# Two blocks of filler products left out at the end of a decoder layer, and the last row turns placed elsewhere

## What was changed

The two blocks of filler products are left out. The turn of the left half is placed inside the last unit, between its first and its second transfer. The sum of the squares of the left half is placed ahead of the turn of the right half, where it stood behind it.

```diff
-WARM, FILL = 13, 6
+WARM = 13
...
             pe.wait_ge(f_ok, NFB)
-            ones_products(FILL)
             by_columns(U_END - 2, f_t, 5, FF // P - 4, False, True, 256)
-            flip_part(5, 0, 7)
-            ones_products(FILL)
             w = w_raw[SLOT[U_END - 1]]
             for kk in range(4):
                 if kk == 0:
                     pe.wait_ge(last_in, 16)
                 if kk == 2:
+                    flip_part(5, 0, 7)
                     arrived(pe, U_END - 1)
                 for i in range(2):
                     c = (2 * kk + i) * 256
                     last = pe.matmul(ps[6][...], f_t[:, FF // P - 4 + kk, :], w[:, c:c + 256], start=False, stop=kk == 3)
             last.then_inc(unit_done, 1)
+            sum_squares(0)
             flip_part(5, 1, 2)
-            sum_squares(0)
             sum_squares(1).then_inc(end_mm, 1)
```

## The program it belongs to

```python
for l in range(DEPTH):
    ...
    x = x + xo @ w_xo[l]
    hf = rms_norm(x, g_ffn[l])
    x = x + (jax.nn.silu(hf @ w_gate[l]) * (hf @ w_up[l])) @ w_down[l]
return rms_norm(x, g_final)      # x * rsqrt(mean(x*x) + EPS) * g
```

## The kernel as it stood

| | before |
|---|---|
| time, median of 3 runs | 248.13 us (246.71 to 248.74) |
| profiled execution, its own time | 247.96 us |
| profiled execution, span of the slowest core | 245.5 us |
| spans of the 8 cores | 240.9 to 245.5 us |
| granted TensorE clock, mean of each core | 0.986 to 0.995 of full speed |
| TensorE matmul busy | 228.0 us (93%) |
| DMA queue of the stream | 89.2% of 16 engines |
| HBM read | 72.89 MB, 298 GB/s over the span |

### One profiled run, no edit

The page is one execution under the profiler, slowest core; times in us unless marked ns, Lnnn a source line. Parts: engine busy times, 40 slices in busy tenths (PEclk is TensorE's granted clock), DMA queues, the critical chain, the costliest instruction groups (busy, mean ns, idle before and its releaser), DMA issues.

```text
span 245.5 us, 3539 instructions; the slowest of 8 cores (240.9 to 245.5 us)
## 1 busy us (share of the span) xinstructions
PE 228.0 (93%) x1458; PEld 156.0 (64%) x1458; DVE 111.6 (45%) x185; ACT 81.1 (33%) x152; POOL 18.7 (8%) x34
## 2 busy tenths in 40 slices
PE   8889799994999999999999999999999999995683
PEld 8889673953888833969687966773333334654553
DVE  2687933416726456699846234304034432500012
ACT  4783328129006044346981031321211111100011
POOL 3000000589200000000000000000000000000000
PEclk9999999999899999999999999999999999999999
DMA  6999999999999145999999999999999999999901
GB/s 153 271 338 344 342 326 341 343 334 342 331 331 331 73 174 191 287 308 367 324 322 330 323 340 340 356 326 350 346 339 348 339 350 338 335 339 315 304 21 43
DMA packets 12255, 73.38 MB, mean 299 GB/s; under 512 B 1488, under 2 KB 2256, under 8 KB 4304
## 3 DMA queue, kind: packets, MB, share of 16 engines
q1 hardware_dynamic: 12096, 73.11, 89.2%
q10 hardware_dynamic: 144, 0.05, 0.2%
HBM read 72.89 MB, written 0.26 MB: 298 GB/s over the span
## 4 chain that ended last, share of the span: by engine, by line
PE 62%; DMA 25%; ACT 3%; issue 3%; SPq 3%; DVE 3%; DVEq 0%; ACTq 0%
DMA w_raw<-stream 25%; PE ps L371 18%; PE ps L344 7%; PE ps L345 7%; PE ps L346 7%; PE ps L382 7%; ACT w_hi L751 1%; PE ps L620 1%; PE ps L579 1%; PE ps L413 1%; PE ps L574 1%; PE ps L552 1%; PE ps L612 1%; PE ps L435 1%; SPq L318 1%
## 5 line engine op out<-in xcount | busy, mean ns | idle before, releaser
L371 PE MATMUL ps<-w_raw,h_f 128*64 128x512 f32 (+1 forms) x192 | 39.4, 561 | 0.0
L968 DVE TENSOR_TENSOR w_lo<-w_raw,w_hi 128x336 fp32r<-128x336 f32 (+2 forms) x16 | 21.3, 1329 | 18.8 <-ACT w_hi L751 18.8
L371 PEld LDWEIGHTS ps<-w_raw,h_f 128*64 128x64 f32 x192 | 13.1, 137 | 21.7 <-issue 20.1
L344 PE MATMUL ps<-w_hi,h_hi 128*128 128x336 f32 x64 | 20.8, 325 | 2.8 <-DVE c_raw L998 1.5
L382 PE MATMUL ps<-w_raw,f_t 128*64 128x256 f32 x144 | 16.8, 382 | 4.9 <-DMA w_raw<-stream 4.8
L346 PE MATMUL ps<-w_hi,h_lo 128*128 128x336 f32 x64 | 20.3, 317 | 0.0
L345 PE MATMUL ps<-w_lo,h_hi 128*128 128x336 f32 x64 | 20.2, 316 | 0.0
L751 ACT ACTIVATE w_hi<-w_raw 128x336 fp32r<-128x336 f32 (+2 forms) x16 | 17.9, 1116 | 7.1 <-issue 3.9
L382 PEld LDWEIGHTS ps<-w_raw,f_t 128*64 128x64 f32 x144 | 10.7, 137 | 10.6 <-issue 6.8
L344 PE MATMUL ps<-h_hi,w_hi 128*128 128x512 f32 x32 | 13.5, 422 | 3.3 <-DVE w_lo L968 3.3
L862 ACT ACTIVATE act_row<-ps 128x256 f32<-128x256 f32 x8 | 3.1, 385 | 38.3 <-PE ps L371 21.2
(11 more groups left out here) (240 smaller groups left out, 419.0 us busy)
## 6 DMA issues: line engine op xcount, KB each, us to landing
w_raw<-stream SPq DMA_DIRECT2D x61, 1024.0 KB, 17.1
w_raw<-stream SPq DMA_DIRECT2D x2, 672.0 KB, 20.7
x_t<-x SPq DMA_DIRECT2D x4, 256.0 KB, 5.3
x_t<-x SPq DMA_DIRECT2D x2, 512.0 KB, 9.1
mem_t<-mem SPq DMA_DIRECT2D x1, 1024.0 KB, 29.6
w_raw<-stream SPq DMA_DIRECT2D x2, 512.0 KB, 31.8
w_raw<-stream SPq DMA_DIRECT2D x1, 768.0 KB, 26.3
w_raw<-stream SPq DMA_DIRECT2D x4, 168.0 KB, 5.7
```

The lines of the kernel that those rows point to most:

```text
L344: pe.matmul(acc, l_hi, r_hi, start=start, stop=False)
L371: last = pe.matmul(ps[bank][i * OWN:(i + 1) * OWN, 0:n], acts[:, k_first + kk, :], w[:, c:c + n], start=start and kk == 0, stop=stop and k ...
L968: dve.tensor_tensor(w_lo[SLOT[u]][:, part], w_raw[SLOT[u]][:, part], fl(w_hi[HI_SLOT[s]][:, part]), ALU.subtract).then_inc(lo_ok, 1)
```

## Timing with the edit

Run time went down by 0.72%.

The kernel with the change takes 246.87 us against 248.67 us before (medians of all 20 runs of each). The ratio is 0.9928, with a 95% interval of 0.9901 to 0.9955: 1.8 us less, between 1.1 and 2.5. In some executions of either kernel some cores of a die run at a lower clock and the time is 12 to 26 us longer; such executions are left out of all ratios and means here.

What follows compares the result with a forecast made beforehand. The stream's landing, then TensorE's program-order chain, bind the end. The chain falls from 8.47 to 5.8 us, up to 2.65 less; with part of a wait staying, 1.8 us off gives 246.3 us, range 244.7 to 248.0.

Steps and rivals of the forecast that it cites:

- up to 2.65 us: End of TensorE's chain, from the end of the last unit but two: 8.47 us before, 5.8 with the change and all data there.
- a wait that stays: Ahead of the last unit but one: its transfer lands at about 231.7 to 232.5, so 0.5 to 1.3 us of waiting remain.
- second block of filler products: Filler on TensorE ahead of the last unit: 1.34 us of the chain, gone with the change.
- first block: Filler on TensorE ahead of the last unit but one: 1.53 us, of which 0.5 to 1.3 cover a wait that stays.
- the moved turn: Left half's turn inside the last unit: its row is copied while that unit's first half runs, removing 0.46 us of waiting.
- the sum of squares ahead of the last turn: Left half's sum, 1.12 us on the chain, costs about 0.65 since it replaces a 0.46 wait; hidden behind VectorE and ScalarE before.
- the wait for the row: After the last unit, ahead of the last turn: 0.46 us before, its place taken by the moved sum of squares.
- the strongest way to the other side: Without filler TensorE's granted clock falls, the 5.8 us about double, the kernel ends near 251 us; held unlikely, slower overall 0.08.

## Review

### Why the prediction was right, and which terms were off

The forecast was 246.3 us, 1.8 below before, from a chain on TensorE that would shorten by up to 2.65 us less a wait that stays. The kernel is 1.8 us faster (ratio 0.9928, 0.9901 to 0.9955).

**The main cause is the second block of filler products.** It stood on TensorE's chain between the turn of the left half and the last unit, when all data of that unit had landed. The prediction took 1.34 us for it from the chain; with that block alone left out, the last unit started without a wait for the stream, and the time from the start of the last unit but one to the issue of the first store, the tail, fell from 10.27 to 8.93 us on all eight cores: 1.34 us.

**The first block stood mostly in a wait, as argued.** The prediction estimated that it covers 0.5 to 1.3 of its 1.53 us. With it left out alone, each core waited 1.11 to 2.38 us for the transfer in its place, and the stretch from one unit to the next was 3.61 us on the mean of the cores against 3.44 before; over all five traces of kernels without this block, it was 3.25. That would be 0.2 us from it, but the only other trace with the block, that with the second block alone left out, has 3.85. The waits themselves give a steadier estimate: in these five traces 38 of 40 cores waited in its place, 1.34 us on the mean, and a block of 1.53 us would have outlasted those waits by 0.29 on the mean. So 0.2 to 0.3 us came from it, and it covered 1.2 to 1.3: the upper end of the estimate. How long a transfer still takes could not be seen before, since on six of eight cores the filler was over later than the landing.

**The moves were mis-sized, with the wrong sign in the sum.** The prediction let the moved turn gain 0.46 us and the sum of squares ahead of the last turn cost 0.65, 0.2 lost in all. With both blocks out and nothing moved the tail is 8.93 us, with the whole change 8.74, and with the sum alone put back 8.38: the turn inside the last unit gains 0.55, the sum costs 0.36, and 0.19 are won. The prediction counted all of the sum's 1.12 us less the wait for the row; in the traces the sum starts before the products of the last unit have ended, and the turn before those of the sum have, so that from the start of the last unit's second half to that of the turn it is 1.98 us with the sum ahead and 1.57 without, where the turn waits 0.48 us for its row. It still is a loss: behind the last turn the sum is hidden, because VectorE and ScalarE work on the right half there.

**The clock did not fall for want of filler.** That was the strongest way to the other side (near 251 us). With the whole change the stream ended on the slowest core with TensorE busy for 1.34 of 3 us, and the granted clock stayed at 1.00 up to the window with the last sum of squares, which took 1.12 us as before. The clock went to its lower level on single cores after waits of 2.03 to 2.76 us for a transfer, with the second block alone left out as well, where the first stood right behind the unit that had waited, and on one core of the kernel before, with both blocks in the program, where two units then took 5.36 us. So the filler did not prevent it. Waits of 2.38 and 2.48 us on other cores left it at 1.00.

**One part was not in the prediction at all.** Device time less the longest span is 1.73 us on the mean with the change and its variants, and 2.32 in 16 executions before. These 0.6 us are no work of TensorE's chain. With the first block alone left out, where the traces show no shorter chain, the time fell by 0.9 us (0.2 to 1.7), mostly through this: the longest span was 0.5 us shorter on the mean, the time outside it 0.7.

**That the total was met is in part luck.** Without the first block the forecast's 2.65 us are 1.12, and the stretch from the start of the last unit but one to the store became 1.54 us shorter; to come to 1.8 the forecast let the first block give some 0.7, and it gave 0.2 to 0.3. These two errors, of about 0.4 us each, cancel. With the 0.6 outside the spans the parts add up to 2.3 or 2.4 us, inside the interval of 1.1 to 2.5 but above the 1.8 that was measured; what makes up that difference is not shown.

**What the time outside the spans is stays open.** The trace of before has a load of 16 KB of code behind its last instruction on three cores, which the changed kernels lack. The Trainium skill, "Runtime: NRT & Kernel Launch", section "Instruction fetch mechanics", says that code comes in blocks of 16 KiB and that crossing a block is mostly hidden. The trace agrees where products were put back at the end of the program: the load was back, and the time outside the spans stayed at 1.69 to 1.77 us. That a load which comes later adds time fits the numbers, but was not shown.

### What to carry to other kernels

Filler that keeps an engine busy is paid in full where the data has already landed, and is nearly free where the engine would wait: look at what ends the wait before and behind each block, not at the engine's busy share. At the end of a chain, put work for the engine into the waits that another engine's chain makes, and not ahead of the instruction that starts that chain: the sum of squares was hidden behind the last turn and cost 0.36 us ahead of it. When single executions differ by more than the effect, compare a stretch that starts where the last wait for a transfer ends, on all cores: here it agreed within 0.02 us on 52 of the 56 cores of seven traces, each compared with those of its own kernel, and settled parts of 0.2 us that no time could.

### What the runs showed that was not expected

The time outside the longest span is not a constant: 1.67 to 1.77 us in 40 executions of the shorter programs, 1.70 to 3.34 in 16 of the kernel before, and 1.69 to 1.77 in 8 of a program as long as that one, whose products of ones stood at its end. And the granted clock of one core fell after idle time of 2.03 us in one trace, but stayed at 1.00 through 2.48 us in another, so that a single wait did not decide it.
